# The opening of a hybrid decoder layer: parameter work and rotation tables first, C laid out by the host, modulation products over two PSUM banks

## The chip, the cores and the metric

The kernel runs on one core of one Trainium2 chip. The metric is the device time of one execution in microseconds (us); lower is better. Before the change the median of three runs is 4076.77 us, and the runs lie between 4071.74 and 4079.26 us.

## The reference

One layer is computed for a prompt of 512 tokens and for eight sample sequences of four tokens. Cut to what the opening has to do:

```
mod = silu(c) @ w_ada + b_ada                       # c: 1 prompt row + 8 sample rows, w_ada: 2048 x 12288
sh1, sc1, gt1, sh2, sc2, gt2 = split(mod, 6)
h = rmsnorm(x, g1) * (1 + sc1) + sh1
z = h @ w_in                                        # the first large products need h, so sh1 and sc1
# S5 branch
dt = exp(log_dt);  lr, li = a_re * dt, a_im * dt
ab = exp(lr) * (cos(li) + i sin(li))
bb = (ab - 1) / a * b                               # 64 groups of 16 channels, 64 states
h_t = ab * h_{t-1} + bb u_t ;  y = Re(c h_t) + d u  # c: s5_c_re, s5_c_im, (64 groups, 16 channels, 64 states)
```

Behind it come the pooling branch, the gated merge, an output projection, and a retrieval over 16384 single-neuron experts that takes most of the time.

## The kernel before

Every engine has its own program, written out by hand in one order, and semaphores join them. All of on-chip memory is one tensor called `arena`, all of PSUM one tensor called `banks`, eight banks of 512 columns. So the names in the rows of a profile tell little and the line numbers tell more.

**The modulation.** `w_ada` is cut into 96 pieces of 128 columns, called slabs here and numbered from 0. Each is 1 MiB and comes in one transfer (L337) into a ring of four places, issued by SyncE. SyncE issues slab n only when the product of slab n-4 has been counted in `product_done`. Between slabs 11 and 12 it issues the load of the token rows `x`: 2 MB of prompt and four copies of 256 KB of samples (L352, L355). Slabs 0 to 31 carry shift 1 and scale 1, which the first large product needs; the others are woven between later products.

A modulation product (`ada`, L613 to L621) is 16 matmuls of 9 by 128 on TensorE, spread over four row groups of bank 2 (L619). Because its result has four partial sums by rows and is wanted by columns, ScalarE copies it to memory (`ada_rows`, L996) and TensorE folds it with one more matmul (`ada_turn`, L611) into columns 128 to 136 of the same bank. That fold is issued at the head of the next modulation product; ScalarE then adds the bias (L997) behind the next copy. `ada_free` counts how often ScalarE has been through. A profile counts each of these matmuls twice, so one product shows as x32 and one fold as x2.

**The S5 parameters.** GpSimd loads them in 7 transfers, then, once VectorE has zeroed the block-diagonal targets (`c_zeroed`), loads C in 16 transfers, each a strided set of runs of 64 numbers (L493). TensorE turns the parameter rows into columns and the initial states too (L639, L643, by way of `turn`, L578), VectorE and ScalarE compute the discretised values (L1412 to L1442), VectorE forms B (L1451, L1455), TensorE transposes C and B (L650, L654), VectorE copies them out (L1462 to L1467). `PAIR` is two pairs of banks used in turn for all transposes; `pair_free` gives one back.

**The order of the opening, before.** TensorE: transposes of c and of the vectors, products 0 to 7, transposes of the S5 parameters and of the states, products 8 to 19, transposes of C and B, products 20 to 31, a last fold, then the 16 transposes of the normalised `x`, then the first large product (L596). VectorE: parameter arithmetic, B, copies of C and B, squares of `x` (L1471), scaling (L1482), rotation tables (L1514 to L1543: sines and cosines of up to 64 steps by doubling), the gains (L1502), and `modulate` (L1490, L1492: 16 blocks, each read out of a transpose). ScalarE handles products 0 to 7, then exp and sin for the parameters, then products 8 to 23, the square root for the norm (L1026), then the rest.

## Time and profile before

| What | Value |
|---|---|
| median of 3 runs | 4076.77 us |
| profiled execution, span from first to last instruction | 4072.5 us (the page gives no other time of it) |
| TensorE busy | 3708.0 us, 91% |
| VectorE busy | 2501.6 us, 61% |
| ScalarE busy | 301.4 us, 7% |
| mean granted TensorE clock over the span | 0.958 |
| mean DMA rate over the span | 308 GB/s |
| first large product (L596) starts | 141.81 us |

How to read it: the span is cut by engines that wait for each other. A share of busy time is an average over the whole execution; what an edit in the opening is worth is read from the rows of the first 142 us, from what each engine waited for there.

### The profile page before, as it was taken

The numbers are of one execution on the slowest core, as the hardware profiler recorded it, in microseconds if no ns is written. First come the engines' busy times: TensorE is split into PE (matmuls) and PEld (weight loads), VectorE is DVE, ScalarE is ACT, GpSimd is POOL, SyncE is SP. The second block draws the span as 40 slices with busy tenths as digits, with TensorE's granted clock in tenths as the row PEclk, the third lists the DMA queues.
The fourth block names the chain that finished last, engine by engine and source line by source line (L and its number), as shares of the span: only waits on it lengthen the run. The fifth ranks groups of instructions, "written<-read, shape, count | busy, mean of one in ns | idle before, by whom it ended". The sixth has DMA issues, their size and how long they took to land.

```text
span 4072.5 us, 50915 instructions
## 1 busy us (share of the span) xinstructions
PE 3708.0 (91%) x21387; PEld 3131.3 (77%) x21387; DVE 2501.6 (61%) x4074; ACT 301.4 (7%) x767; POOL 760.5 (19%) x627
## 2 busy tenths in 40 slices
PE   6899799999997889969995779999998998999998
PEld 4677577777786778867884668888787887888887
DVE  3319920012489985676888867666667666666665
ACT  1010010011000010001001210000000000000000
POOL 1000000000000012242232224222323222232321
PEclk9899899999998899989997999999999999999999
DMA  9564345475342259998777889999999999999996
GB/s 327 220 252 177 127 169 187 175 258 198 136 145 99 87 230 400 421 377 329 300 310 261 289 314 421 421 421 421 418 421 416 421 421 401 421 421 421 419 403 263
DMA packets 204459, 1254.17 MB, mean 308 GB/s; under 512 B 19991, under 2 KB 53263, under 8 KB 53942
## 3 DMA queue, kind: packets, MB, share of 16 engines
q1 hardware_dynamic: 84631, 611.24, 38.7%
q0 software_dynamic: 85360, 613.98, 36.9%
q10 hardware_dynamic: 34240, 25.69, 2.0%
q8 instruction: 170, 2.79, 0.3%
q14 instruction: 58, 0.48, 0.0%
HBM read 1224.65 MB, written 26.54 MB: 307 GB/s over the span
## 4 chain that ended last, share of the span: by engine, by line
PE 39%; DMA 37%; DVE 19%; issue 4%; POOL 1%; ACT 0%; DVEq 0%; SPq 0%; POOLq 0%; ACTq 0%
PE banks L596 27%; DMA arena<-peer_v,arena 23%; DMA arena<-peer_u,arena 12%; PE banks L892 6%; DVE arena L1299 3%; DVE arena L1289 2%; PE banks L619 2%; PE banks L578 1%; DMA arena<-w_ada 1%; DVE arena L1961 1%; POOL arena L526 1%; PE banks L921 1%; DVE arena L1587 1%; DVE arena L1958 1%; DVE arena L1597 0%
## 5 line engine op out<-in xcount | busy, mean ns | idle before, releaser
L892 PE MATMUL banks<-arena 128*128 128x256 f32 x8192 | 1801.3, 382 | 78.5 <-DVE arena L1985 59.0
L892 PEld LDWEIGHTS banks<-arena 128*128 128x128 f32 x8192 | 1567.7, 192 | 304.4 <-issue 87.8
L596 PE MATMUL banks<-arena 128*128 128x256 f32 (+1 forms) x6432 | 1524.8, 398 | 11.5 <-DMA arena<-w_out 6.2
L596 PEld LDWEIGHTS banks<-arena 128*128 128x128 f32 x6432 | 1225.6, 192 | 276.3 <-issue 12.5
L1299 DVE SCALAR_TENSOR_TENSOR arena<-arena 128x2048 f32<-128x2048 f32 x285 | 670.1, 2351 | 384.6 <-DMA arena<-peer_v,arena 382.9
L1289 DVE SCALAR_TENSOR_TENSOR arena<-arena 128x2048 f32<-128x2048 f32 x288 | 654.5, 2291 | 231.7 <-DMA arena<-peer_u,arena 226.6
L526 POOL DMA_INDIRECT arena<-peer_u,arena x288 | 410.7, 1426 | 1921.7 <-DVE arena L1289 898.0
L526 POOL DMA_INDIRECT arena<-peer_v,arena x288 | 324.5, 1127 | 815.2 <-DVE arena L1299 739.8
L578 PE MATMUL banks<-arena 128*128 128x128 f32 (+4 forms) x413 | 73.2, 311 | 90.4 <-DVEq L1270 42.1
L1165 ACT ACTIVATE arena<-banks 128x256 f32<-128x256 f32 x128 | 48.8, 384 | 1392.4 <-PE banks L892 1392.4
L986 ACT ACTIVATE arena<-banks 128x288 f32<-128x288 f32 (+1 forms) x160 | 63.6, 398 | 1020.1 <-PE banks L596 1008.2
L578 PEld LDWEIGHTS banks<-arena 128*128 128x128 f32 (+4 forms) x413 | 51.6, 157 | 111.9 <-DVEq L1270 43.0
L1731 DVE TENSOR_TENSOR arena<-arena 128x288 f32<-128x288 f32 (+1 forms) x32 | 14.1, 440 | 194.8 <-ACT arena L986 194.8
L921 PE MATMUL banks<-arena 128*128 128x128 f32 x512 | 78.2, 307 | 51.8 <-DVEq L1964 51.8
L619 PE MATMUL banks<-arena 128*9 128x128 f32 x3072 | 125.2, 314 | 0.0
L921 PEld LDWEIGHTS banks<-arena 128*128 128x128 f32 x512 | 70.2, 213 | 59.9 <-DVEq L1964 58.9
L1974 DVE TENSOR_TENSOR arena<-arena 128x256 f32<-128x256 f32 x128 | 77.8, 618 | 28.1 <-DMA arena<-gates 28.1
L500 POOL DMA_DIRECT2D new_s_re_sample<-arena x2 | 1.3, 652 | 492.4 <-DVEq L1270 492.4
L619 PEld LDWEIGHTS banks<-arena 128*9 128x9 f32 x3072 | 82.8, 101 | 11.3
L694 PE MATMUL banks<-arena 128*32 128x64 f32 (+1 forms) x1152 | 26.5, 242 | 70.5 <-DVEq L1601 42.0
L1490 DVE TENSOR_SCALAR arena<-banks,arena 128x256 f32<-128x256 f32 x48 | 25.3, 540 | 105.3 <-PE banks L578 103.8
L1985 DVE SCALAR_TENSOR_TENSOR arena<-banks,arena 128x256 f32<-128x256 f32 x128 | 61.1, 479 | 39.5 <-PE banks L892 38.4
(275 smaller groups left out, 1624.5 us busy)
## 6 DMA issues: line engine op xcount, KB each, us to landing
arena<-peer_ut SPq DMA_DIRECT2D x128, 1024.0 KB, 9.3
arena<-peer_vd SPq DMA_DIRECT2D x128, 1024.0 KB, 9.1
arena<-w_ada SPq DMA_DIRECT2D x96, 1024.0 KB, 7.2
arena<-w_in SPq DMA_DIRECT2D x96, 1024.0 KB, 4.9
arena<-w_out SPq DMA_DIRECT2D x32, 1024.0 KB, 9.0
arena<-peer_wq SPq DMA_DIRECT2D x32, 1024.0 KB, 4.8
arena<-w_proj_b SPq DMA_DIRECT2D x16, 1024.0 KB, 5.1
arena<-w_proj_a SPq DMA_DIRECT2D x16, 1024.0 KB, 8.1
```

What stands on the lines that cost most here:

```text
L526: nc.gpsimd.indirect_dma_start(buf[r], None, i_[table], bass.IndirectOffsetOnAxis(ap=(ids[a] if a < 2 else ixS)[:, k:k + 1], axis=0),).the ...
L578: last = flip(out, in_, ident[0:in_.shape[0], 0:in_.shape[0]])
L596: last = mm(out, w, src[:, b, :], start=k == 0, stop=k == len(blocks) - 1)
L619: last = mm(ADA[32 * q:32 * q + C9, 0:128], cT[:, k, :], slab16[j][:, k, :], start=k < 4, stop=k >= KD - 4)
L892: last = mm(dense_out(m), slab16[j][:, k, :], rows[:, k, :], start=k == 0, stop=k == KD - 1)
L921: last = mm(GATE[q % 4][:, 128 * i:128 * i + 128], hot[q % 2][0][:, i, :], hot[q % 2][1][:, i, :], start=True, stop=True)
L986: fn(out, src, func, **kw).then_inc(s["acc_free"], 1)
L1165: fn(hid[n // PER % 2][:, n % PER, :], dense_out(m), ACT.Gelu).then_inc(s["h_read"], 1)
L1289: v.scalar_tensor_tensor(out=row, in0=row, scalar=1.0, in1=xa[a], op0=ALU.mult, op1=ALU.mult, accum_out=acts[a][:, k:k + 1]).then_inc(s["b ...
L1299: v.scalar_tensor_tensor(out=own_sum, in0=row, scalar=wts[a][:, k:k + 1], in1=own_sum, op0=ALU.mult, op1=ALU.add).then_inc(s["buf_used"], 1)
L1974: tt(h, h, gate_buf[c % 2][:, :, n % CHUNK], ALU.mult).then_inc(s["gate_done"], 1)
L1985: v.scalar_tensor_tensor(out=late_sum[d], in0=dense_out(m), scalar=gain, in1=late_sum[d], op0=ALU.mult, op1=ALU.add).then_inc(s["sum_read" ...
```

## The change

Four edits are made together.

1. **Order on TensorE and ScalarE.** The transposes of the S5 parameters and states stand ahead of all modulation products. Then come products 0 to 11, the transposes of C and B, and products 12 to 31. ScalarE does exp and sin ahead of its first product, and the square root behind product 19.
2. **Order on VectorE.** The rotation tables stand right behind the discretisation, ahead of B, of the copies of C and B, and of the norm of `x`.
3. **C.** The host lays C out so that two transfers of 256 KB, runs of 2 KB, bring it (`c_nat`). VectorE writes the two halves of the block-diagonal form by four multiplications with a column of ones and zeros (`group`), and signals `c_laid`. The two zeroings and the semaphore `c_zeroed` go.
4. **Two banks.** Product e uses bank 2 or bank 7 in turn while e is below 32, with two row buffers. The matmuls of product e wait for ScalarE's pass over product e-2, and the fold of e-1 is issued behind the matmuls of e and waits for ScalarE's pass over e-1. `product_done` is counted at the fold. From product 32 on only bank 2 is used, and the matmuls wait as the fold does.

```diff
+        def ada_bank(e):
+            return bank[7] if e % 2 and e < GT1 else bank[2]
...
-            pool.wait_ge(s["c_zeroed"], 1)
             for k, name in enumerate(("s5_c_re", "s5_c_im")):
-                src = i_[name].rearrange("(a b g) c q -> b g c a q", b=NB, g=2)
-                for b in range(NB):
-                    for g in range(2):
-                        r = 32 * b + 16 * g
-                        dma(c_wide[k][r:r + 16, :, 64 * g:64 * g + 64], src[b, g]).then_inc(s["c_weights_in"], 16)
+                dma(c_nat[k].rearrange("p a q -> p (a q)"), i_[name]).then_inc(s["c_weights_in"], 16)
...
             def ada_turn():
 
                 pe.wait_ge(s["ada_free"], ada_.step())
-                return mm(ADA[:, 128:128 + C9], ada_rows, fold[:, 0:C9], start=True, stop=True)
+                e = ada_.n - 1
+                mm(ada_bank(e)[:, 128:128 + C9], ada_rows[(e + 1) % 2], fold[:, 0:C9], start=True, stop=True
+                   ).then_inc(s["product_done"], 1)
 
             def ada():
 
                 j = arrived()
-                ada_turn()
+                e = ada_.n
+                if e > 0:
+                    pe.wait_ge(s["ada_free"], e if e < GT1 else e + 1)
                 for k in range(KD):
                     q = k % 4
-                    last = mm(ADA[32 * q:32 * q + C9, 0:128], cT[:, k, :], slab16[j][:, k, :],
-                              start=k < 4, stop=k >= KD - 4)
-                last.then_inc(s["product_done"], 1)
+                    mm(ada_bank(e)[32 * q:32 * q + C9, 0:128], cT[:, k, :], slab16[j][:, k, :],
+                       start=k < 4, stop=k >= KD - 4)
+                ada_turn()
...
+            dve.wait_ge(s["c_weights_in"], 32)
+            for k in range(2):
+                for g in range(2):
+                    did(ts(c_wide[k][:, :, ST * g:ST * g + ST], c_nat[k], group[g], None, ALU.mult))
+            signal("c_laid")
             dve.wait_ge(s["b_weights_in"], 32)
...
+    for name in ("s5_c_re", "s5_c_im"):
+        arrays[name] = np.ascontiguousarray(
+            arrays[name].reshape(NA, NB, 2, GC, ST).transpose(1, 2, 3, 0, 4)).reshape(P, NA * ST)
```

TensorE at the start of its program, before. L578 are transposes, L634 a clearing matmul, L611 a fold, L619 the matmuls of one product; in brackets stands what an instruction waits for.

```order
L578 MATMUL banks<-arena 128x96 [waits pair_free,vec_in]
L578 MATMUL banks<-arena 128x56
L634 MATMUL banks<-arena 128x128 [waits col_ready]
L611 MATMUL banks<-arena 128x9 [waits ada_free,ring_full0]
L619 MATMUL banks<-arena 9x128 x16
L611 MATMUL banks<-arena 128x9 [waits ada_free,ring_full1]
L619 MATMUL banks<-arena 9x128 x16
```

The same place now, with L646 the clearing matmuls, L612 a fold and L623 the matmuls of a product.

```order
L578 MATMUL banks<-arena 128x96 [waits pair_free,vec_in]
L578 MATMUL banks<-arena 128x56
L578 MATMUL banks<-arena 128x32 [waits pair_free,rows_laid]
L578 MATMUL banks<-arena 128x32 x2
L578 MATMUL banks<-arena 128x128 [waits pair_free,h0_in]
L578 MATMUL banks<-arena 128x128 x3
L646 MATMUL banks<-arena 128x128 [waits col_ready]
L646 MATMUL banks<-arena 128x128
L623 MATMUL banks<-arena 9x128 [waits ring_full0]
L623 MATMUL banks<-arena 9x128 x15
L612 MATMUL banks<-arena 128x9 [waits ada_free]
L623 MATMUL banks<-arena 9x128 [waits ada_free,ring_full1]
```

The transposes of parameters and states have moved ahead of eight products, and the fold now stands behind the matmuls of its product.

TensorE behind product 11 now: the transposes of C, which wait for `c_laid`, and of B, which wait for `bb_ready`. They stood behind product 19 before and waited there for `c_weights_in` and `bb_ready`.

```order
L612 MATMUL banks<-arena 128x9 [waits ada_free]
L578 MATMUL banks<-arena 128x128 [waits pair_free,c_laid]
L578 MATMUL banks<-arena 128x128 x7
L578 MATMUL banks<-arena 128x128 [waits pair_free]
L578 MATMUL banks<-arena 128x128 x7
L578 MATMUL banks<-arena 128x128 [waits pair_free,bb_ready]
L578 MATMUL banks<-arena 128x128 x7
L578 MATMUL banks<-arena 128x128 [waits pair_free]
L578 MATMUL banks<-arena 128x128 x7
L623 MATMUL banks<-arena 9x128 [waits ada_free,ring_full0]
```

VectorE now, from the last rows of the rotation tables (L1471 to L1476) over the C masks (L1482) and B (L1490, L1494) to the squares of `x` (L1510). Before, B stood directly behind the discretisation, and the tables behind the scaling of `x`.

```order
L1471 COPY arena<-arena 128x2048 [waits dve_step]
L1472 COPY arena<-arena 128x1024
L1473 MEMSET arena 128x64
L1475 MEMSET arena 128x32 [waits dve_step]
L1476 MEMSET arena 128x256
L1482 TENSOR_SCALAR arena<-arena 128x8x64 [waits c_weights_in,dve_step]
L1482 TENSOR_SCALAR arena<-arena 128x8x64 x3
L1490 TENSOR_TENSOR arena<-arena 64x512 [waits dve_step,pair_free,b_weights_in]
L1490 TENSOR_TENSOR arena<-arena 64x512 x3
L1494 TENSOR_TENSOR arena<-arena 64x32x16 [waits dve_step]
```

The tables and the masks now stand ahead of everything that TensorE waits for behind product 11.

## Rows read from the trace of the kernel before

**Rows 1.** The page: the chain that ended last, by engine
```profile
PE 39%; DMA 37%; DVE 19%; issue 4%; POOL 1%; ACT 0%; DVEq 0%; SPq 0%; POOLq 0%; ACTq 0%
```

**Rows 2.** The chain of waits, 0 to 450 us: start, length, what
```profile
43.70 17.47 DMA arena<-w_ada
...
141.81 8.03 PE banks L596 x32
```

**Rows 3.** Timeline of TensorE: start, length, line, [idle before and releaser]
```profile
61.21 0.60 PE L611 MATMUL banks<-arena 128*128 128x9 f32 x2 [4.85 <-DMA arena<-w_ada]
...
64.29 0.56 PE L611 MATMUL banks<-arena 128*128 128x9 f32 x2 [0.65 <-ACT arena L997]
...
67.33 0.56 PE L611 MATMUL banks<-arena 128*128 128x9 f32 x2 [0.65 <-ACT arena L997]
...
84.85 4.86 PE L578 MATMUL banks<-arena 128*128 128x128 f32 x24
...
93.05 1.06 PE L619 MATMUL banks<-arena 128*9 128x128 f32 x32
...
120.32 1.90 PE L619 MATMUL banks<-arena 128*9 128x128 f32 x32
```

**Rows 4.** Timeline of ScalarE
```profile
66.75 0.28 ACT L996 ACTIVATE arena<-banks 128x128 f32<-128x128 f32 x1 [2.60 <-PE banks L619]
...
98.63 1.28 ACT L1026 ACT_TABLE_LOAD   x1
...
123.41 0.27 ACT L997 ACTIVATE arena<-banks,arena 128x9 f32<-128x9 f32 x1 [0.69 <-PE banks L611]
```

**Rows 5.** Timeline of VectorE
```profile
9.89 0.21 DVE L1398 COPY arena<-arena 32x128 f32<-32x128 f32 x1
...
41.62 1.10 DVE L1408 COPY arena<-banks 128x256 f32<-128x256 f32 x2 [0.66 <-PE banks L578]
43.06 0.19 DVE L1412 TENSOR_TENSOR arena<-arena 128x32 f32<-128x32 f32 x1 [0.34 <-ACT arena L1015]
...
47.45 0.19 DVE L1424 TENSOR_TENSOR arena<-arena 128x32 f32<-128x32 f32 x1 [2.12 <-ACT arena L1020]
...
49.82 2.61 DVE L1451 TENSOR_TENSOR arena<-arena 64x512 f32<-64x512 f32 x4
52.46 1.40 DVE L1455 TENSOR_TENSOR arena<-arena 64x512 f32<-64x512 f32 x2
...
86.86 0.69 DVE L1462 TENSOR_SCALAR arena<-banks 128x512 f32<-128x512 f32 x1 [28.91 <-PE banks L578]
...
92.36 2.29 DVE L1471 SCALAR_TENSOR_TENSOR arena<-arena 128x2048 f32<-128x2048 f32 x1
...
100.17 3.68 DVE L1482 TENSOR_SCALAR arena<-arena 128x2048 f32<-128x2048 f32 x3 [0.43 <-ACT arena L1026]
104.08 0.09 DVE L1514 MEMSET arena<- 128x32 f32 x1 [0.23 <-DVE arena L1482]
...
128.80 0.31 DVE L1502 SCALAR_TENSOR_TENSOR arena<-arena 128x144 f32<-128x144 f32 x1
```

**Rows 6.** Stretches: busy us and count of each engine, PEclk, DMA share, GB/s
```profile
10.00:20.00 10.00, 6.88 (x103) 4.67 (x102) 0.10 (x1) 0.88 (x4) 5.00 (x10) 1.00 1.03 336
60.00:70.00 10.00, 7.21 (x102) 4.73 (x102) 0.00 (x0) 1.09 (x6) 0.00 (x0) 1.00 1.01 420
90.00:100.00 10.00, 7.41 (x170) 6.17 (x174) 9.57 (x12) 3.10 (x10) 0.00 (x0) 0.96 0.64 219
120.00:130.00 10.00, 4.34 (x43) 3.09 (x44) 9.49 (x19) 0.71 (x3) 0.00 (x0) 0.50 0.71 271
```

**Rows 7.** The slabs of w_ada, 0 to 145 us: issue to landing
```profile
DMA to landing us min/median/max: 4.8/7.6/17.5
```

**Rows 8.** The prompt rows x: when they were issued
```profile
L352 SPq DMA_DIRECT2D arena<-x_prompt x1: 435/435/435, 40.5 to 40.5; - x1
```

**Rows 9.** DMA issues, 0 to 145 us: count, size, median us to landing
```profile
arena<-state_s_im POOLq DMA_DIRECT2D x2, 64.0 KB, 3.4
```

More of the change, by code:

```diff
@@ L239, in layer @@
         ident, iota16, corr = V(CON, 128), V(CON + 128, 16), V3(CON + 144, 4, 16)
-        fold, half_pi = V(CON + 208, 32), V(CON + 240, 1)
+        fold, half_pi, group = V(CON + 208, 32), V(CON + 240, 1), [V(CON + 241 + g, 1) for g in range(2)]
         vecs = V(VT, 56)
@@ L282, in layer @@
         c_wide = (V3(MG + 3328, NA, 128), V3(MG + 4352, NA, 128))
+        c_nat = [V3(PH + 3072 + 512 * k, NA, ST) for k in range(2)]
         b_nat = (V3(MG + 5376, 32, GC), V3(MG + 5888, 32, GC))
@@ L631, in _ @@
                   (Z[:, 0:56], A[0:56, vec_rows + 128:vec_rows + 256])])
-            pe.wait_ge(s["col_ready"], 1)
-            mm(ADA[:, 0:128], ada_rows, ada_rows, start=True, stop=True)
-            for m in range(8):
-                ada()
             pe.wait_ge(s["rows_laid"], 1)
@@ L643, in _ @@
             turn([((X, Z)[k][:, 128 * u:128 * u + 128], h0_rows[k][:, u, :]) for k in range(2) for u in range(2)])
+            pe.wait_ge(s["col_ready"], 1)
+            for j in range(2):
+                mm(ada_bank(j)[:, 0:128], ada_rows[0], ada_rows[0], start=True, stop=True)
             for m in range(12):
                 ada()
-            pe.wait_ge(s["c_weights_in"], 16 * 16)
+            pe.wait_ge(s["c_laid"], 1)
             for k in range(2):
@@ L655, in _ @@
                        b_wide[k][:, 4 * a:4 * a + 4, :].rearrange("p a b -> p (a b)")) for a in range(NA)])
-            for m in range(12):
+            for m in range(12, GT1):
                 ada()
-            ada_turn().then_inc(s["product_done"], 1)
+            ada_turn()
             def rows_to_columns(src, k):
@@ L818, in _ @@
             mixer(0)
-            ada_turn().then_inc(s["product_done"], 1)
+            ada_turn()
             pe.wait_ge(s["xn_ready"], 2)
@@ L1009, in _ @@
             act.wait_ge(s["mods_ready"], 1)
-            for m in range(8):
-                ada(m)
             dt, lr, ph, phabs = (V(PH + 64 + 32 * j, 32) for j in range(4))
@@ L1020, in _ @@
             fn(phabs, phabs, ACT.Sin, scale=-1.0, bias=half_pi).then_inc(s["act_to_dve"], 1)
-            for m in range(8, 24):
+            for m in range(20):
                 ada(m)
@@ L1028, in _ @@
             rooted()
-            for m in range(24, GT1):
+            for m in range(20, GT1):
                 ada(m)
@@ L1443, in _ @@
             settle()
+            pw = [V(PH + 448 + 32 * j, 32) for j in range(6)]
+            cs_, sn_ = V(PH + 64 + 96, 32), V(PH + 64 + 64, 32)
+            tc, tsn = V3(E, 32, L), V3(E + 2048, 32, L)
+            did(v.memset(tc[:, :, 0:1], 1.0))
+            did(v.memset(tsn[:, :, 0:1], 0.0))
+            did(cp(pw[0], cs_))
+            did(cp(pw[1], sn_))
+            settle()
+            n = 1
+            while n < L:
+                w1, w2 = V3(PH + 1024, 32, n), V3(PH + 2048, 32, n)
+                pr, pi = bc(pw[0], 2, n), bc(pw[1], 2, n)
+                did(tt(w1, tc[:, :, 0:n], pr, ALU.mult))
+                then(tt(w2, tsn[:, :, 0:n], pi, ALU.mult))
+                did(tt(tc[:, :, n:2 * n], w1, w2, ALU.subtract))
+                settle()
+                did(tt(w1, tc[:, :, 0:n], pi, ALU.mult))
+                then(tt(w2, tsn[:, :, 0:n], pr, ALU.mult))
+                did(tt(tsn[:, :, n:2 * n], w1, w2, ALU.add))
+                did(tt(pw[2], pw[0], pw[0], ALU.mult))
+                did(tt(pw[3], pw[1], pw[1], ALU.mult))
+                did(tt(pw[4], pw[0], pw[1], ALU.mult))
+                settle()
+                did(tt(pw[0], pw[2], pw[3], ALU.subtract))
+                did(ts(pw[1], pw[4], 2.0, None, ALU.mult))
+                settle()
+                n *= 2
+            did(cp(V3(E + 4096, 32, L), bc(lr, 2, L)))
+            did(cp(V3(E + 6144, 32, NS), bc(lr, 2, NS)))
+            did(v.memset(V(HL, 64), 0.0))
+            settle()
+            did(v.memset(V3(E + 4096, 32, L)[:, :, 0:1], 0.0))
+            did(v.memset(V3(E + 6144, 32 * SEQS, STEPS)[:, :, 0:1], 0.0))
+            settle()
+            dve.wait_ge(s["c_weights_in"], 32)
[3 more added lines that the diff above has]
+            signal("c_laid")
             dve.wait_ge(s["b_weights_in"], 32)
@@ L2063, in constants @@
     c[:, 240] = math.pi / 2
+    for g in range(2):
+        c[:, 241 + g] = np.arange(P) // GC % 2 == g
     c[:, NCON:NCON + 128] = np.arange(128)
```

54 lines of the change are left out of this document (10 added, 44 removed).

## The prediction, as it stood before the changed kernel ran

> **What bounds the kernel now.** I read the page first, for the chain that ended last: it lies on TensorE, on DMA and on VectorE [rows 1]. So time taken out of a stage passes to the end if that stage is on the chain. The chain of waits shows that the first 142 us are: it runs over slabs of w_ada, modulation products and VectorE, and the first large product starts at 141.81 us [rows 2]. From there it goes on through back-to-back large products. Nothing behind waits for a fixed moment; every transfer there is issued when a place in a ring or a bank comes free. So I take the shift of that start as the shift of the whole, and the question is when the first large product starts.
>
> The timelines then show what sets it. In the middle of the opening one modulation product takes 67.33 - 64.29 = 3.04 us, of which 0.65 us is TensorE idle until ScalarE has been through [rows 3, 4]. Early on TensorE waits for slabs instead, last at 61.21 us, when slab 12 lands 17.47 us after its issue with the x rows ahead of it [rows 2, 3]. The last product ends at 120.32 + 1.90 = 122.22 us and ScalarE ends the last bias at 123.68 us [rows 3, 4], but VectorE is in the rotation tables, which run from 104.08 to 128.80 us, and only then starts the gains [rows 5]. So 5.1 us at the end are VectorE's, and the rest is the row of products.
>
> The clock: products take 1.90 us for their matmuls at 120.32 us, where the granted clock is 0.50, that is 1.2 GHz, and 1.06 us at 93.05 us, where it is 0.96, about 2.4 GHz [rows 3, 6]. At 60 to 70 us the stretch says 1.00 but one product still fills 3.04 - 0.65 = 2.39 us, so I take the durations, and the lower level, for the early part. The higher level came right behind the transposes of C and B, which kept TensorE busy for 4.86 us [rows 3].
>
> **The change, part by part.** I follow the new order from the start of the span.
>
> Start. The S5 rows are laid at 9.89 + 0.21 = 10.1 us [rows 5]. The states' transfers are issued about 4 to 5 us in and take 3.4 us [rows 9], so they are there by some 8.5 us. TensorE then turns both, 7 transposes at 4.86 / 24 = 0.20 us [rows 3], 1.4 us, and VectorE copies the states for 1.10 us [rows 5]. I put the start of the parameter arithmetic at 13.6 us, against 43.06 us. It keeps its length of 49.82 - 43.06 = 6.8 us with ScalarE's exp and sin in it [rows 5], and ends at 20.4 us.
>
> Tables, 128.80 - 104.08 = 24.7 us [rows 5]: 45.1 us. Four C masks over 128 x 512: below, a quarter of the scaling's 3.68 / 3 = 1.23 us for 2048 elements, 0.31 us each; above, 0.69 us, the nearest 128 x 512 operation, which reads PSUM [rows 5]. I take 0.5 us, near the middle, since the write is in runs of 64: 2.0 us, bounds 1.2 and 2.8. So `c_laid` comes at 47.1 us. B takes 2 x (52.46 + 1.40 - 49.82) = 8.1 us [rows 5], to 55.2 us. The copies of C and B took 92.36 - 86.86 = 5.5 us with transposes between them [rows 5]; the second transposes of B must wait for a pair that the first copies free, so TensorE is through at about 60 us, bounds 58 and 63.
>
> Products 0 to 11. ScalarE cannot touch product 0 before its sines end, 47.45 - 43.06 = 4.4 us into the arithmetic, at 18 us. So the fold of product 1 waits until about 18.6 us, where TensorE began its third product at 18.45 us before. From there a product costs 2.4 to 2.5 us, by TensorE or by its slab (below). Product 7 ends near 34 us, product 11 near 44 us. TensorE then stands for `c_laid` (3 us) and `bb_ready` (5 us more). This new wait has all remaining products queued behind it, and SyncE's slabs behind those. It costs less than it looks, because DMA has work: x was issued at 40.5 us and slab 12 was used at 61.21 us, 20.7 us later [rows 3, 8]; now x is issued near 34 us and slab 12 lands near 55 us, with slabs 13 to 15 queued behind it until 62 us.
>
> Products 12 to 31, twenty of them from 60 us. By TensorE at the lower clock: 20 x 2.39 = 47.8 us, to 107.8 us, if the 0.65 us goes altogether. ScalarE needs about 0.5 us a pass, and it now has the 1.90 us of the next matmuls to do it under; if that cover were gone, the 0.65 us would be back. By DMA: slab 16 is issued at 62.4 us, lands at best 4.8 us later [rows 7], and each further one takes 1.049 MB / 420 GB/s = 2.50 us [rows 6]: slab 31 at 67.2 + 37.5 = 104.7 us, its product and fold done at 107.1 us. The two bounds lie within 1 us, so a faster TensorE clock would gain 0.7 us and no more. I add 0.5 us for the table load of 1.28 us before the square root [rows 4], now in the row of products without slack for all of it: 108.3 us.
>
> End. From the end of the last matmuls to the last bias was 1.46 us (122.22 to 123.68). Now the fold of product 30 stands in front, which is already in the 108.3, and the same 1.5 us follows: gains at 109.9 us instead of 128.80. VectorE has its norm done by then: squares from 60.5 us, 7 us, the square root behind product 19 near 80 us, scaling to 84 us. From the gains to the first large product it was 141.81 - 128.80 = 13.0 us, paced by VectorE's modulation; before, two transposes lay ready, now one at least. First large product at 122.9 us: 18.9 us earlier.
>
> At nothing: C in 2 transfers for 16 frees GpSimd for 7 us, which nobody waited for, and takes short runs out of the stretch at 10 to 20 us, where DMA moved 336 GB/s at a full share [rows 6]. Its gain of up to some 5 us on the early slabs is hidden by VectorE's chain, which sets 60 us. If that chain were faster, it would show. The zeroings that go lay ahead of a wait of VectorE. `product_done` at the fold comes 0.3 us later for the later slabs; large products of 8.03 us cover it [rows 2]. Two more clearing matmuls and the constants' 1 KB: under 0.5 us.
>
> The Trainium skill speaks against edit 4: "TensorE: Matmul & The Clock Gate", section "HAM oscillation — how this bites in real kernels", tells of a thin kernel in which double-buffering PSUM gave no further gain. By that page the 0.65 us would stay; by the idle row before every fold it goes. The page "DMA: Bandwidth & Descriptors", section "Specifications", gives about 358 GB/s as what HBM yields to a core; by it a slab would cost 2.93 us and the gain would be 13.6 us. This trace does not agree at 60 to 70 us, with 420 GB/s.
>
> Sum: the profiled span of 4072.5 us becomes 4053.6. The median of the runs stands 4.3 us above that span, and 4076.8 - 18.9 gives 4057.9 us; I say 4058.
>
> **The rivals.** (a) The second bank doesn't do what it says: each product still takes 3.04 us, since the fold waits for ScalarE's pass over the product before. For it, TensorE does still wait on `ada_free` at every fold. Against it, 1.90 us of matmuls now lie between. 60 + 20 x 3.04 = 120.8 us instead of 108.3: the gain falls to 6.4 us, 4070.4.
>
> (b) The slabs come slower: 336 GB/s as at 10 to 20 us, 3.12 us each [rows 6]. Slab 31 lands at 114.0 us and its product ends at 116.5 us, 8.2 us later: gain 10.7 us, 4066. Against it are the 420 GB/s later; for it, that TensorE used slabs only every 3.04 us there, and that part of that rate was a backlog.
>
> (c) VectorE's chain, now ahead of everything, is 6 us late (parameters land late, or the copies and transposes of C and B take each other's turns): TensorE restarts at 66 us. All of it passes on: gain 13 us, 4064.
>
> (d) Slower: the four places of the ring all stand full while TensorE waits until 60 us, and afterwards each slab takes as long as the slowest did, 17.5 us from issue to landing [rows 7], with four in flight. That is 4.4 us each: 20 x 4.4 = 88 us, 148 us, the gains at 149.6 us and the end 20.8 us later, 4098. For it, the slowest landing is from this very stretch. Against it, those 17.5 us had 3 MB of x in front. It decides from (128.80 - 1.6 - 60) / 20 = 3.36 us a slab, 13.4 us of landing time.
>
> (e) More is gained: TensorE leaves 1.2 GHz early and VectorE's chain ends at 56 us. Then DMA alone bounds: 22 to 26 us, 4053.
>
> **How the numbers follow.** My forecast with its own 4054 to 4062 has 0.58, (a) 0.11, (b) 0.10, (c) 0.09, (d) 0.04, (e) 0.08. The range 4051 to 4068 takes in (b), (c) and (e) and leaves (a), (d) and the tails. About 0.2%, 8 us, is what a measurement can tell from no change. Faster by more: 0.58 + 0.10 + 0.09 + 0.08 = 0.85. Within: (a), 0.11. Slower: 0.04.
>
> **What would show it.** In the changed profile: parameter arithmetic on VectorE at about 13.6 us; a wait of TensorE for VectorE from about 44 to 60 us; product after product every 2.4 to 2.5 us from then on, with no idle before the fold on ScalarE; gains about 110 us; first L596 at about 123 us; and from there the same distance to the end. It is wrong if products stay at 3.04 us, if slabs land more than 2.6 us apart, if TensorE restarts after 63 us, or if the distance from the first large product to the end has grown.

## The result, and the profile after

The changed kernel takes 4058.28 us, the median of five runs between 4057.37 and 4063.74, against 4076.77 us before (five runs, 4071.74 to 4079.26). The ratio is 0.9959, with a 95% interval of 0.9947 to 0.9972. The forecast was 4058. In a later group of runs the same kernel took 4061.66 us against 4078.42, a ratio of 0.9956 (0.9942 to 0.9970).

The profiled execution took 4061.45 us, with a span of 4059.3 us. The profile of before had a span of 4072.5 us. So the two profiled executions lie 13.2 us apart, the medians 18.5 us. Both numbers are needed below.

TensorE's timeline after (start, length, engine, line, operation, count, in brackets the idle time before and what ended it):

```profile
14.77 1.38 PE L623 MATMUL banks<-arena 128*9 128x128 f32 x32
19.18 0.60 PE L612 MATMUL banks<-arena 128*128 128x9 f32 x2 [3.04 <-ACT arena L1000]
...
47.78 3.68 PE L578 MATMUL banks<-arena 128*128 128x128 f32 x16 [3.38 <-DVEq L1270]
57.55 3.65 PE L578 MATMUL banks<-arena 128*128 128x128 f32 x16 [6.10 <-DVE arena L1502]
61.13 1.90 PE L623 MATMUL banks<-arena 128*9 128x128 f32 x32
...
64.71 1.06 PE L623 MATMUL banks<-arena 128*9 128x128 f32 x32
...
68.31 1.06 PE L623 MATMUL banks<-arena 128*9 128x128 f32 x32 [0.91 <-DMA arena<-w_ada]
...
71.72 1.90 PE L623 MATMUL banks<-arena 128*9 128x128 f32 x32 [2.03 <-DMA arena<-w_ada]
...
104.96 1.06 PE L623 MATMUL banks<-arena 128*9 128x128 f32 x32 [1.10 <-DMA arena<-w_ada]
...
107.45 1.79 PE L623 MATMUL banks<-arena 128*9 128x128 f32 x32 [1.11 <-DMA arena<-w_ada]
...
124.09 9.72 PE L596 MATMUL banks<-arena 128*128 128x288 f32 x32 [2.35 <-DVEq L1270]
```

Read against [rows 3]: the idle 0.65 us before each fold is gone, and from 68 us on what TensorE waits for is a slab. The last two products start 107.45 - 104.96 = 2.49 us apart, where it was 3.04. The first large product starts at 124.09 us, against 141.81 us in [rows 2]: 17.7 us earlier.

VectorE's timeline after, at its turning points:

```profile
14.44 0.19 DVE L1411 TENSOR_TENSOR arena<-arena 128x32 f32<-128x32 f32 x1 [1.68 <-ACT arena L1015]
...
21.27 0.09 DVE L1447 MEMSET arena<- 128x32 f32 x1
...
45.96 1.67 DVE L1482 TENSOR_SCALAR arena<-arena 128x512 f32<-128x512 f32 x4
47.81 2.61 DVE L1490 TENSOR_TENSOR arena<-arena 64x512 f32<-64x512 f32 x4 [0.17 <-DVE arena L1482]
...
56.12 0.69 DVE L1501 TENSOR_SCALAR arena<-banks 128x512 f32<-128x512 f32 x1 [0.18 <-DVE arena L1494]
...
111.27 0.31 DVE L1541 SCALAR_TENSOR_TENSOR arena<-arena 128x144 f32<-128x144 f32 x1 [25.50 <-ACTq L1033]
```

These answer to [rows 5]: the arithmetic starts at 14.44 us and not at 43.06, the tables run from 21.27 to 45.96 us, and VectorE stands 25.50 us before the gains, waiting for ScalarE's last bias; before, it had been 5 us late for them.

Stretches after (columns as in [rows 6]: the last three are PEclk, DMA share and GB/s):

```profile
10.00:20.00 10.00, 6.90 (x87) 5.28 (x91) 4.52 (x23) 3.98 (x10) 0.00 (x0) 0.94 1.02 416
60.00:70.00 10.00, 8.78 (x176) 6.60 (x174) 9.35 (x12) 2.01 (x10) 0.00 (x0) 0.84 0.84 310
70.00:80.00 10.00, 7.19 (x102) 4.71 (x102) 0.00 (x0) 1.04 (x6) 0.00 (x0) 0.50 1.01 419
80.00:90.00 10.00, 8.20 (x137) 5.55 (x136) 3.68 (x3) 3.23 (x10) 0.00 (x0) 0.67 1.01 421
```

DMA moves 416 GB/s at 10 to 20 us, where it was 336 with C's short runs. From 70 us on it runs at 419 to 421 GB/s: it is the bound of the second half of the opening.

**Where 4.5 us of the profiled span went.** The opening is 17.7 us shorter, the span only 13.2. The first S5 matmul, a fixed place behind the first 16 large products, shows where. The first row is of before, the second of after (minimum, median, maximum of one in ns, then first and last start in us):

```profile
L680 PE MATMUL banks<-arena x1152: 262/270/468, 286.9 to 1444.2; 32*128 32x64 f32 x171, 32*128 32x32 f32 x21
```

```profile
L682 PE MATMUL banks<-arena x1152: 262/270/472, 272.6 to 1432.2; 32*128 32x64 f32 x171, 32*128 32x32 f32 x21
```

From the first large product to there it was 286.9 - 141.8 = 145.1 us and is 272.6 - 124.1 = 148.5 us. Of these 3.4 us, 1.7 are the first large product itself, 9.72 us long instead of 8.03 [rows 2], at a granted clock of 0.83 in its stretch: it began at 1.2 GHz. The other 1.7 us are spread over 16 pairs of a large and a modulation product.

### The profile page after: what moved, and what is told of

It reads as the page before. It is cut to its first block, busy times and chain, and to the rows that moved or that the text cites. A ratio compares the mean times of both kernels' runs of the same rounds, so it can differ in the third digit from the quotient of the medians.

```text
span 4059.3 us, 50906 instructions
## 1 busy us (share of the span) xinstructions
PE 3713.6 (91%) x21389; PEld 3128.5 (77%) x21389; DVE 2501.2 (62%) x4077; ACT 301.0 (7%) x767; POOL 751.9 (19%) x613
## 4 chain that ended last, share of the span: by engine, by line
DMA 38%; PE 36%; DVE 20%; issue 4%; POOL 1%; ACT 0%; DVEq 0%; SPq 0%; ACTq 0%; POOLq 0%
PE banks L596 25%; DMA arena<-peer_v,arena 22%; DMA arena<-peer_u,arena 13%; PE banks L894 6%; DVE arena L1299 3%; DVE arena L1289 2%; PE banks L623 1%; POOL arena L526 1%; PE banks L578 1%; DVE arena L1966 1%; PE banks L923 1%; DVE arena L1592 1%; DMA arena<-x_rows 1%; DMA arena<-w_ada 1%; DVE arena L1963 1%
## 5 line engine op out<-in xcount | busy, mean ns | idle before, releaser
L596 PE MATMUL banks<-arena 128*128 128x256 f32 (+1 forms) x6432 | 1525.6, 398 | 11.4 <-DMA arena<-w_out 6.1
L578 PE MATMUL banks<-arena 128*128 128x128 f32 (+4 forms) x413 | 74.7, 314 | 91.8 <-DVEq L1270 44.0
L578 PEld LDWEIGHTS banks<-arena 128*128 128x128 f32 (+4 forms) x413 | 52.6, 159 | 112.9 <-DVEq L1270 45.1
L623 PE MATMUL banks<-arena 128*9 128x128 f32 x3072 | 116.9, 300 | 15.6 <-DMA arena<-w_ada 15.0
L623 PEld LDWEIGHTS banks<-arena 128*9 128x9 f32 x3072 | 80.8, 98 | 43.2 <-issue 19.0
L1990 DVE SCALAR_TENSOR_TENSOR arena<-banks,arena 128x256 f32<-128x256 f32 x128 | 61.1, 479 | 40.2 <-PE banks L894 39.4
```

The source lines that it names most:

```text
L578: last = flip(out, in_, ident[0:in_.shape[0], 0:in_.shape[0]])
L596: last = mm(out, w, src[:, b, :], start=k == 0, stop=k == len(blocks) - 1)
L623: mm(ada_bank(e)[32 * q:32 * q + C9, 0:128], cT[:, k, :], slab16[j][:, k, :], start=k < 4, stop=k >= KD - 4)
L1990: v.scalar_tensor_tensor(out=late_sum[d], in0=dense_out(m), scalar=gain, in1=late_sum[d], op0=ALU.mult, op1=ALU.add).then_inc(s["sum_read" ...
```

## The experiments

Each kernel was compared with the kernel before on the same chip. Three chips were used: one for the first four experiments, one for the next four, one for the last four. So across these groups the ratios compare, and the medians only roughly. Two landmarks from each profile settle more than the times, which scatter by 3 to 5 us to either side: the start of the first large product (A) and the first S5 matmul (B).

| Kernel | A, us | B, us | B - A | median, us | ratio to before (95%) |
|---|---|---|---|---|---|
| before | 141.8 | 286.9 | 145.1 | 4076.77 | |
| changed | 124.1 | 272.6 | 148.5 | 4058.28 | 0.9959 (0.9947, 0.9972) |
| changed, again | 124.7 | 273.2 | 148.5 | 4061.66 | 0.9956 (0.9942, 0.9970) |
| banks only | 139.7 | 289.6 | 149.9 | 4076.73 | 1.0000 (0.9991, 1.0010) |
| C only | 136.9 | 283.7 | 146.8 | 4071.07 | 0.9986 (0.9977, 0.9996) |
| order only | 135.9 | 281.1 | 145.2 | 4069.08 | 0.9982 (0.9972, 0.9992) |
| all but banks | 133.6 | 278.7 | 145.1 | 4066.53 | 0.9974 (0.9964, 0.9983) |
| all but C | 127.1 | 275.7 | 148.6 | 4066.29 | 0.9976 (0.9967, 0.9985) |
| half slabs | 112.7 | 262.5 | 149.8 | 4050.85 (one run) | |
| fold first | 122.5 | 269.3 | 146.8 | 4054.01 | 0.9946 (0.9933, 0.9960) |
| tables late | 123.1 | 269.9 | 146.8 | 4065.49 | 0.9975 (0.9966, 0.9984) |
| samples in one load | 121.6 | 268.5 | 146.9 | 4057.91 | 0.9948 (0.9935, 0.9962) |
| samples, fold first | 125.0 | 273.1 | 148.1 | 4052.94 | 0.9936 (0.9923, 0.9950) |
| samples, fold first, tables late | 116.8 | 263.6 | 146.8 | 4047.70 | 0.9924 (0.9911, 0.9938) |

The landmarks come from one profile each, and A scatters too. Changed, changed again and fold first run the same opening and have A at 124.1, 124.7 and 122.5 us; the two kernels with the samples in one load and the tables early have 121.6 and 125.0 us. A difference in A of less than about 3.4 us is shown only where the rows give its cause. B - A is steadier. With the first large product taken at 8.03 us in every kernel, it is 146.8 or 146.9 us in the seven kernels with the fold behind the matmuls, and 145.1 or 145.2 us in the seven with the fold ahead.

### The second bank alone

```diff
-        ada_rows = V(AR, 128)
+        ada_rows = [V(AR, 128), V(AT, 128)]
...
-        ACC, ADA, YBANK = (bank[0], bank[1]), bank[2], bank[7]
+        ACC, YBANK = (bank[0], bank[1]), bank[7]
+        def ada_bank(e):
+            return bank[7] if e % 2 and e < GT1 else bank[2]
```

The functions `ada_turn` and `ada` are those of the changed kernel; the order of the opening and C's transfers are those of before.

> The kernel before with edit 4 alone (two banks, fold behind the matmuls). Theory (each edit removes one of several bounds that lie close together, VectorE's chain next): products come every 2.4 to 2.5 us where ScalarE was waited for, the twentieth ends near 77 us instead of 85, but the tables still follow the copies of C and B, the norm and the square root, so VectorE reaches the gains near 122 us instead of 128.8 and the first large product starts near 135 us, 7 us earlier; time about 4070. Rival (the second bank is what brings the whole gain): first large product near 124 us, time about 4059.

Measured: A at 139.7 us, 2.1 us earlier, which is within the scatter, and B 2.7 us later than before; the time is unchanged, ratio 1.0000. The theory had A at 135 us and the time near 4070 us, and neither came. TensorE's timeline of this kernel shows why:

```profile
63.55 1.90 PE L627 MATMUL banks<-arena 128*9 128x128 f32 x32 [13.75 <-DMA arena<-w_ada]
...
117.44 0.59 PE L616 MATMUL banks<-arena 128*128 128x9 f32 x2 [0.53 <-ACT arena L1007]
...
127.44 9.95 PE L582 MATMUL banks<-arena 128*128 128x128 f32 x42 [8.04 <-DVE arena L1503]
```

TensorE stood 13.75 us for slab 12 behind x, was through with all folds at 118 us, and then stood 8.04 us for VectorE, whose tables still came last. Alone, this edit trades one bound for two others, and adds the costlier place of the fold in the products behind the opening.

### C alone

```diff
-            pool.wait_ge(s["c_zeroed"], 1)
...
-                        dma(c_wide[k][r:r + 16, :, 64 * g:64 * g + 64], src[b, g]).then_inc(s["c_weights_in"], 16)
+                dma(c_nat[k].rearrange("p a q -> p (a q)"), i_[name]).then_inc(s["c_weights_in"], 16)
...
+            dve.wait_ge(s["c_weights_in"], 32)
+            for k in range(2):
+                for g in range(2):
+                    did(ts(c_wide[k][:, :, ST * g:ST * g + ST], c_nat[k], group[g], None, ALU.mult))
```

> The kernel before with edit 3 alone (C laid out by the host, masks on VectorE ahead of B). Theory: the early slabs land faster, slab 5 about 4 us earlier than 31.58, and all behind them moves by that: first large product near 138 us, time about 4073. Rival (C's short runs cost nothing, since slabs are used every 3.04 us anyway): unchanged at 141 to 142 us, time 4076.

Measured: A at 136.9 us, 4.9 us earlier, and 4071.1 us. The theory holds, a little stronger than expected. C's short runs were on the path of before: they made the first slabs late, and everything behind kept the distance.

### Order alone

The opening's order on TensorE, ScalarE and VectorE as in the changed kernel, with one bank and C in 16 transfers.

```diff
-            for m in range(8):
-                ada()
             pe.wait_ge(s["rows_laid"], 1)
...
-            for m in range(12):
+            for m in range(12, GT1):
                 ada()
...
+            pw = [V(PH + 448 + 32 * j, 32) for j in range(6)]
...
             dve.wait_ge(s["b_weights_in"], 32)
...
-            pw = [V(PH + 448 + 32 * j, 32) for j in range(6)]
```

The lines that begin with `pw` are the whole block of the tables on VectorE, moved ahead of B.

> The kernel before with edits 1 and 2 alone (order on TensorE, ScalarE and VectorE; one bank, C in 16 transfers into zeroed tiles). Theory: TensorE restarts with product 12 near 60 us, and then each product takes 3.04 us at the lower clock and 2.0 at the higher, so twenty end near 118 to 120 us; VectorE no longer last; first large product near 133 us, 8 to 9 us earlier; time about 4068. Rival (order brings nothing without the second bank): 141 us.

Measured: A at 135.9 us, 5.9 us earlier; I had expected 133. Products went on at 3.04 us to the end: all of the last eighteen folds show the same 0.65 us of idle time before them. The tables are off the end, which gives the 5 us that VectorE was late before.

### Everything but the second bank

`ada_turn`, `ada` and ScalarE's copies of before, in the changed kernel:

```diff
-                mm(ada_bank(e)[:, 128:128 + C9], ada_rows[(e + 1) % 2], fold[:, 0:C9], start=True, stop=True
-                   ).then_inc(s["product_done"], 1)
+                return mm(ADA[:, 128:128 + C9], ada_rows, fold[:, 0:C9], start=True, stop=True)
...
                 j = arrived()
+                ada_turn()
```

> The changed kernel with edit 4 undone (one bank, fold ahead of the matmuls). Theory: restart near 61 us as in the changed kernel, then 3.04 us a product for most of twenty, first large product near 133 us, 9 us later than with two banks; its large products run at 9.07 us a pair with a modulation product, not 9.17; time about 4067. Rival (DMA sets the pace with one bank too, since TensorE is warm behind the transposes): 125 to 126 us.

Measured: A at 133.6 us, 9.5 us later than in the changed kernel, as the theory said. TensorE's timeline:

```profile
57.72 3.65 PE L574 MATMUL banks<-arena 128*128 128x128 f32 x16 [3.02 <-DVE arena L1492]
64.07 0.36 PE L607 MATMUL banks<-arena 128*128 128x9 f32 x2 [0.65 <-ACT arena L991]
66.07 0.36 PE L607 MATMUL banks<-arena 128*128 128x9 f32 x2 [0.65 <-ACT arena L991]
...
113.48 0.56 PE L607 MATMUL banks<-arena 128*128 128x9 f32 x2 [0.65 <-ACT arena L991]
116.52 0.57 PE L607 MATMUL banks<-arena 128*128 128x9 f32 x2 [0.65 <-ACT arena L991]
```

Same restart near 61 us, then 3.04 us a product behind ScalarE instead of 2.49 us behind DMA. Its B - A is that of before, 145.1 us, so the two-bank code is what lengthened that part. By time it is a ratio of 0.9974 against 0.9959 and 0.9956, with intervals that overlap; the landmark and the rows carry this reading. Alone the second bank was worth nothing: its gain needs the other edits.

### Everything but C's layout

```diff
-                dma(c_nat[k].rearrange("p a q -> p (a q)"), i_[name]).then_inc(s["c_weights_in"], 16)
+                for b in range(NB):
+                    for g in range(2):
+                        r = 32 * b + 16 * g
+                        dma(c_wide[k][r:r + 16, :, 64 * g:64 * g + 64], src[b, g]).then_inc(s["c_weights_in"], 16)
```

> The changed kernel with edit 3 undone (C in 16 transfers of short runs into zeroed tiles, no masks). Theory: VectorE's chain sets TensorE's restart with product 12, and it is about 2 us shorter without masks, 59 us; but the early slabs come later and with them x and slab 12, near 60 us, and DMA has about 4 us more to do before slab 31; the first large product comes near 127 us, 3 us later than in the changed kernel; time about 4061. Rival (C's layout is hidden by VectorE's chain, as I predicted blind): 122 to 124 us.

Measured: A at 127.1 us, 3.0 us later than changed and 2.4 us later than the latest of the three profiles with changed's opening. The theory that the early slabs reach through to the end holds, and the prediction's claim that VectorE's chain hides them is refuted. TensorE's timeline:

```profile
55.92 3.50 PE L582 MATMUL banks<-arena 128*128 128x128 f32 x16 [3.80 <-DVE arena L1504]
63.36 1.89 PE L627 MATMUL banks<-arena 128*9 128x128 f32 x32 [3.94 <-DMA arena<-w_ada]
```

TensorE was ready for product 12 at 59.4 us, but the slab came at 63.4. The time, 4066.3 us, lies 5 to 8 us above the changed kernel and not 3. The intervals of the ratios overlap, and the rest I cannot place.

### Half of each slab

```diff
             for m in range(12, GT1):
-                whole(w_ada, m)
+                slab(w_ada[m], 1, part=SLAB // 2)
```

> The changed kernel, but of slabs 12 to 31 of w_ada only the first half is loaded; the products run over what lies in the ring, so its values for shift 1 and scale 1 are not the layer's. Theory (from product 16 on the changed kernel is held by DMA at 2.49 us a slab, not by TensorE or ScalarE): products follow each other every 1.3 us at the higher clock, the last ends near 90 us, and the first large product starts near 106 us, 18 us earlier. Rival (TensorE at the lower clock, 2.39 us a product, sets the pace as much): the last product ends near 108 us and the first large one starts at 122 to 124 us.

This kernel leaves out half of the weights of these slabs, so its outputs are not the layer's; only its profile is read.

Measured: A at 112.7 us, 11.4 us earlier than changed. The theory had 18 us. DMA was the bound: with half the bytes the products come sooner, down to 1.31 us apart (at 81.69 and 83.00 us), so TensorE's own work does not fill 2.49 us. But products still came 1.9 us apart on average, and TensorE still waited for slabs, once for 3.35 us, at only 243 GB/s in the stretch from 70 to 80 us: with half-size transfers the four places of the ring do not keep DMA busy. So this run bounds the claim and does not give the pace of TensorE alone.

### The fold ahead of the matmuls again, from product 32 on

```diff
+                if e >= GT1:
+                    ada_turn(False)
+                elif e > 0:
+                    pe.wait_ge(s["ada_free"], e)
...
+                if e >= GT1:
+                    last.then_inc(s["product_done"], 1)
+                else:
+                    ada_turn()
```

> The changed kernel, with the fold ahead of the matmuls again for products 32 and later (one bank there in both). Theory: the fold behind the 9-wide matmuls costs TensorE 0.10 us more than ahead of them, 9.17 us instead of 9.07 for a large product with a modulation product; it goes, so the first large product stays at 124 us and the distance from it to the first S5 matmul falls by 1.6 us, with up to 6 us for all 64 such products; time 4052 to 4056. Rival (the distance grew by the clock alone): distance unchanged, time 4058.

Measured: 4054.0 us, within the theory's 4052 to 4056. Its ratio's interval overlaps that of the changed kernel, so the rows and B - A decide. The two timelines beside each other, changed first:

```profile
142.91 1.06 PE L623 MATMUL banks<-arena 128*9 128x128 f32 x32
143.91 0.39 PE L612 MATMUL banks<-arena 128*128 128x9 f32 x2
144.15 8.01 PE L596 MATMUL banks<-arena 128*128 128x288 f32 x32
152.09 1.06 PE L623 MATMUL banks<-arena 128*9 128x128 f32 x32
153.08 0.39 PE L612 MATMUL banks<-arena 128*128 128x9 f32 x2
153.32 8.01 PE L596 MATMUL banks<-arena 128*128 128x288 f32 x32
```

```profile
142.36 8.03 PE L596 MATMUL banks<-arena 128*128 128x288 f32 x32
150.22 0.29 PE L612 MATMUL banks<-arena 128*128 128x9 f32 x2
150.44 1.06 PE L626 MATMUL banks<-arena 128*9 128x128 f32 x32
151.43 8.03 PE L596 MATMUL banks<-arena 128*128 128x288 f32 x32
```

Large product to large product it is 153.32 - 144.15 = 9.17 us with the fold behind, and 151.43 - 142.36 = 9.07 us ahead. Nothing waits in either; the fold shows 0.39 us instead of 0.29. Over 16 pairs that is 1.6 us: B - A is 146.8 us, of which 1.7 is the first large product at the lower clock (9.72 us here too), and 145.1 is left, as before. From the first to the last S5 matmul it took 1159.6 us in the changed kernel and 1154.4 us here, so the other 48 such products account for a part of that difference too. The pair on one chip below points the same way.

### The tables behind the norm

```diff
-            for m in range(20):
+            for m in range(14):
                 ada(m)
...
-            pw = [V(PH + 448 + 32 * j, 32) for j in range(6)]
...
             dve.wait_ge(s["c_weights_in"], 32)
...
             normalise(x1[0], x1[0])
+            pw = [V(PH + 448 + 32 * j, 32) for j in range(6)]
```

Again `pw` begins the whole block of the tables. The loop is ScalarE's, which takes the square root of the norm behind 14 products and not 20.

> The changed kernel with edit 2 undone in part: masks and B right behind the discretisation, the tables behind the norm, and the square root behind product 13. Theory: TensorE's 13 us of waiting between products 11 and 12 go, the ring never stands full, DMA stays busy, and slab 31 lands 2.5 to 3.5 us earlier: the first large product starts near 121 us and the tables, ended near 90 us, are in nobody's way; time about 4055. Rival (the tables' place ahead is what removed VectorE from the end, so they are last again): 128 us or later, time above 4061.

Measured: A at 123.1 us, 1.0 us earlier, not 3, and within the scatter of A. B is 2.7 us earlier, the difference being a first large product of 8.03 us. The time is 4065.5 us, above the changed kernel. Part of the theory fell: TensorE no longer stood for VectorE between products 11 and 12, but it stood for slab 12 instead, and the stretches of this kernel show what DMA did:

```profile
59.19 1.90 PE L623 MATMUL banks<-arena 128*9 128x128 f32 x32 [8.59 <-DMA arena<-w_ada]
```

```profile
40.00:45.00 5.00, 3.53 (x69) 2.37 (x68) 0.00 (x0) 0.87 (x4) 0.00 (x0) 0.80 1.01 419
45.00:50.00 5.00, 4.36 (x30) 3.92 (x31) 2.97 (x5) 0.44 (x2) 0.00 (x0) 0.85 1.07 215
50.00:55.00 5.00, 0.61 (x6) 0.37 (x4) 2.00 (x4) 0.00 (x0) 0.00 (x0) 0.83 1.01 205
```

For ten microseconds the 16 engines are fully busy at half their rate. This is when the four copies of the sample rows go in, each into 32 partitions. The next experiment but one loads them in one transfer, and the slow stretch goes. The rival had the time right (above 4061) and its place wrong, as the first large product did not come late. Why the median is 4065.5 us while the profiled execution, 4061.5, has a shorter opening than the changed kernel's, I cannot say; the last kernel below has the tables in the same place and is the fastest.

### The changed kernel again, the sample rows in one transfer, and the combinations

These four ran on one chip. The sample rows, laid out four times by the host:

```diff
-                    for r in range(4):
-                        sp.dma_start(A[32 * r:32 * r + 32, X1[0] + 2 * D:X1[0] + 3 * D],
-                                     i_["x_sample"].rearrange("s t d -> (s t) d")).then_inc(s["x_in"], 16)
+                    sp.dma_start(x1[0][:, 2, :], i_["x_sample"]).then_inc(s["x_in"], 16)
...
-            dve.wait_ge(s["x_in"], 80)
+            dve.wait_ge(s["x_in"], 32)
```

> The changed kernel itself, unedited, on the chip of this group. Theory (what I took for its time, 4058 us from five runs, is its time): median 4056 to 4062. Rival (five runs were lucky; the kernels with the same middle ran at 4065 us): 4063 or more.

Measured: 4061.7 us, at the upper end of the theory's 4056 to 4062 and under the rival's 4063. The ratio repeats, 0.9956 after 0.9959.

> The changed kernel with the sample rows laid out four times by the host and loaded in one transfer over 128 partitions, for four transfers over 32. Theory (the ten microseconds at about 210 GB/s are these four, and VectorE's chain hides them, as it sets the restart at 61 us and slab 16 is asked for only at 63.5): the slow stretch goes, slab 12 lands about 5 us earlier, but the first large product stays within 1 us of 124. Rival (DMA is the bound throughout): first large product near 120 us.

Measured: 4057.9 us, A at 121.6 us. The slow stretch is gone:

```profile
45.00:50.00 5.00, 1.93 (x9) 1.93 (x10) 4.49 (x11) 0.00 (x0) 0.00 (x0) 0.81 1.02 423
50.00:55.00 5.00, 1.69 (x9) 1.34 (x7) 4.83 (x9) 0.00 (x0) 0.00 (x0) 0.84 1.02 423
...
60.00:65.00 5.00, 5.00 (x108) 4.02 (x106) 4.55 (x5) 0.88 (x4) 0.00 (x0) 0.83 0.20 41
```

As the theory said, most of what is saved turns into DMA idling at 41 GB/s from 60 to 65 us, with the ring full while TensorE waits for VectorE. The last product starts at 106.8 us in place of 107.5 to 108.0, within the 1 us of the theory. A came 2.5 to 3.0 us earlier; the remainder is TensorE's clock behind that product, whose matmuls took 1.06 us here and 1.79 us in the changed kernel. The kernel below with the same opening has A at 125.0 us. So one load alone gains nothing in A that these profiles show.

What it gains lies later, for the same rows are loaded a second time, from 801 to 808 us on. These are the first large products behind that load, changed first:

```profile
830.07 10.28 PE L596 MATMUL banks<-arena 128*128 128x288 f32 x32 [6.10 <-DMA arena<-w_out]
```

```profile
821.00 8.03 PE L594 MATMUL banks<-arena 128*128 128x288 f32 x32 [1.50 <-DMA arena<-w_out]
```

Two large products earlier, one starts just as this load is issued, at 805.46 and at 800.99 us. From there it took 24.6 us with four loads and 20.0 us with one. In other kernels it took 23.6 us (changed, again) and 22.0 us (fold first) with four loads, and 20.5 us (samples, fold first) with one.

That four loads into 32 partitions run at half rate agrees with what the Trainium skill says under "SBUF — State Buffer", section "Door 1: The DMA port swizzle (why `[64,N]` ≈ `[32,N]`)": the rate depends on how many of the 16 ports the partitions of a transfer reach, and 32 neighbouring ones reach half. The trace agrees, with 205 to 216 GB/s against 423.

> The changed kernel with the sample rows in one transfer and the fold ahead of the matmuls from product 32 on. Theory: first large product as without the fold's edit, and the rest 3 to 5 us shorter by the fold; time 4 to 5 us under the unedited one. Rival (the fold brings nothing): equal to the one with the sample rows alone.

Measured: 4052.9 us, 5.0 us below the sample rows alone, although its profiled opening was the later of the two (first large product at 125.0 us, 11.04 us long, at the lower clock). The theory had it where it was without the fold's edit, at 121.6 us. The fold's place is worth about 5 us on this pair, whose intervals overlap.

> Sample rows in one transfer, fold ahead of the matmuls from product 32 on, and the tables behind the norm with the square root behind product 13. Theory: TensorE no longer stands between products 11 and 12 and DMA does not slow, so slabs follow each other at 2.49 us from start to end but for the 3 MB of x: last product near 103 us, first large product near 118 us; time 4047 to 4052, the best of all. Rival (putting the tables late costs later, as its 4065 us alone suggested): above 4054.

Measured: 4047.7 us (4045.7 to 4049.0), A at 116.8 us, 1.2 us earlier than the theory had it. One step of the theory missed: TensorE still stood 3.98 us for slab 12, at 53.0 us, after 8.59 us with the tables late alone. Stretches of this kernel:

```profile
50.00:55.00 5.00, 1.99 (x33) 1.23 (x33) 4.88 (x4) 0.00 (x0) 0.00 (x0) 0.72 1.02 421
55.00:60.00 5.00, 4.72 (x70) 3.17 (x70) 2.84 (x7) 2.47 (x7) 0.00 (x0) 0.60 1.01 419
60.00:80.00 20.00, 13.94 (x272) 9.86 (x272) 18.87 (x64) 3.39 (x16) 0.00 (x0) 0.83 1.01 418
80.00:100.00 20.00, 15.23 (x272) 10.70 (x272) 8.11 (x15) 3.94 (x18) 0.00 (x0) 0.74 1.01 419
```

DMA runs at 418 to 421 GB/s through the whole of it. Neither the late tables nor the one load of the samples alone gained more of A than it scatters by; together they gained 7 to 8 us. With the tables late, TensorE waited for slab 12 behind the slow load; with one load, the ring stood full while TensorE waited for VectorE. Each had been hidden by the other's bound. This kernel is 0.76% faster than before, where the change as given brought 0.41%.

## Why the prediction was right, and where it was not

**What bounds the opening.** Right: the row of products behind ScalarE, then VectorE's tables. That a shift of the first large product passes to the end holds, less what was added behind it.

**Start and VectorE's chain.** The arithmetic started at 14.44 us, not 13.6. ScalarE's table load of 1.28 us for the exp, at 12.88 us, now stands between VectorE and the result, where before it ran under a wait. The arithmetic's 6.8 us and the tables' 24.7 us kept their length. The masks took 1.67 us for 2.0, at 0.42 us each between the bounds of 0.31 and 0.69. TensorE restarted at 61.1 us, for 60.

**Products 12 to 31.** Both bounds were near each other, as said, and DMA was the one that held. TensorE went to the higher clock behind the transposes and product 12 and started products 13, 14 and 15 at 63.40, 64.71 and 66.02 us, 1.31 us apart, which brought nothing, as slab 16 came at 68.3 us (67.2 predicted). Slabs 16 to 18 then came 3.4 us apart before the pace was 2.49, about 2 us that I had not counted. Product 31 and the fold of product 30 were done at 109.8 us for 108.3, and the gains came at 111.3 us for 109.9.

**The first large product** at 124.1 us for 122.9: a gain of 17.7 us for 18.9.

**The step that failed: "At nothing".** Two of its claims were wrong. `product_done` at the fold, with the fold moved behind the matmuls, was said to be covered by the large products. Nothing waited for it, but the move lengthened TensorE's own row by 0.10 us a time; it costs about 5 us over the kernel (fold first, and the pair on one chip). I had costed the wait and not the place in the row. And C's layout was said to be hidden by VectorE's chain: taking it away alone costs 3.0 us of A (2.4 to 4.6 us against the three profiles of changed's opening), since TensorE then waits for slab 12 rather than for VectorE. In the changed kernel slab 12 landed at 57.7 us, 3.4 us ahead of TensorE's restart; without the layout TensorE had it at 63.4 us.

**That the total came out at 4058 has some luck in it.** From the profiled span I forecast 4053.6, and it was 4059.3 us: 1.2 us from the opening, 3.4 us between A and B, and 1.1 us from there on. The prediction named a grown distance from the first large product to the end as a sign that it is wrong, and that distance grew by 4.5 us. By that sign its reckoning behind the opening was wrong, although the total came out. The median of before lay 4.3 us above its profiled span, of which 2.1 us are the fixed part of an execution (4061.45 - 4059.3), and the rest was scatter, which the median of the changed kernel did not have in the same direction.

**The rivals.** (a), products still at 3.04 us, is refuted: they came 2.49 us apart, and the second bank gained 9.5 us of A. Alone it gained no time (4076.7 us), but for another reason than (a) gives: slab 12 and VectorE were the next bounds. The Trainium skill's case of double-buffered PSUM without further gain, under "TensorE: Matmul & The Clock Gate", section "HAM oscillation — how this bites in real kernels", agrees with the time of the second bank alone, and not with that of the changed kernel. (b): slabs came at 419 to 421 GB/s and not at 336. The Trainium skill's figure of about 358 GB/s, under "DMA: Bandwidth & Descriptors", section "Specifications", does not hold in this trace either. (c): 1 us late, not 6. (d): the slowest slab took 21.4 us from issue to landing and cost nothing: it had x in front and landed before TensorE came to it. (e) did not come; with three more edits the kernel reached 4047.7.

**Open.** Why the medians of the kernels "all but C" and "tables late" lie 4 us or more above what their openings suggest. And from the first to the last S5 matmul, fold first took 1154.4 us where the kernel before, with the fold in the same place, took 1157.3. Of these 2.9 us, 2.4 lie at the second load of x: from the large product that starts with that load to the second one behind it took 22.0 us, where it was 24.4 (819.29 to 843.71 us). What made that difference is not shown.

## What to carry to other kernels

When several bounds lie within a few microseconds of each other, an edit's worth is read from what is next in line, and edits that are worth nothing alone can be worth most together: here the second bank alone gave 0, and with the order and the layout 9.5 us. An edit costed at nothing because no one waits for it still takes its place in the row of the engine that is the bound; price it as an instruction, by its neighbours. A small load into a quarter of the partitions can hold the DMA engines for twice its time: look for a full DMA share with half the bytes, and for every other place where the same load is issued.

## What the runs showed of the hardware

- A matmul of 9 columns with a 128 x 128 stationary operand adds 0.10 us more to the row behind 16 matmuls with 9-wide stationary operands than ahead of them: 9.17 against 9.07 us for the group with nothing waiting, and 1.7 us more from A to B, 16 groups, in the seven kernels with the fold behind than in the seven with it ahead. The profiles do not show why.
- Transfers into 32 partitions each moved 205 to 216 GB/s at a DMA share of 1.01 to 1.07; the same bytes in one transfer over 128 partitions moved 423 GB/s.
- The first large product took 8.03, about 9.7 or about 11.0 us in kernels whose TensorE had the same transposes ahead of it, by when the granted clock rose from 1.2 to 2.4 GHz. That is 3 us of scatter from this place alone, and a reason to compare openings by where a product starts and not by when it ends. The transposes stretch too: from the first of them to the large product it was 12.7 us (108.91 to 121.63) and 14.0 us (111.02 to 125.02) in two kernels with the same opening.
- The profile of before shows a granted clock of 1.00 in every stretch up to 90 us, though the matmuls of one product took 1.90 us at 61.74 us, as they do where it shows 0.50. After the change the stretches at 60 to 70 and 70 to 80 us show 0.84 and 0.50. In that early part of before, the durations are the better witness.
